# Attention by units of 128 query-head rows in a hybrid decoder block on eight cores

## The chip, the cores and the metric

The kernel runs on the eight NeuronCores of one Trainium2 chip (trn2), cores 0 to 3 on one die and 4 to 7 on the other. Every core runs the same program on its own rows; no core waits for another. The time is the device time of the slowest core in microseconds. Engines: TensorE (PE, with its weight loads PEld), VectorE (DVE), ScalarE (ACT), GpSimd (POOL) and SyncE (SP), which issues all transfers.

## What is computed

One block on x of 1024 rows and 1024 columns, in float32:

```python
h = rms_norm(x, norm_mix)
q, k, v, qi, ki, wi, u, gates = split(h @ w_in)      # 8 query heads of 64, one k and v
q = rms_norm(q per head, q_norm); k = rms_norm(k, k_norm)
score[t, s] = sum_h wi[t, h] * relu(qi[t, h] . ki[s])      # 8 indexer heads
keep the 256 best causal keys of each row t
logits = q . k / 8 - slope[h] * (t - s); p = softmax over the kept keys; a = p @ v
p2 = multiscale_pool(u, w_pool_group) * pool_scale
merged = sigmoid(g_attn) * (a @ w_branch_attn) + sigmoid(g_pool) * (p2 @ w_branch_pool)
x = x + merged @ w_out
h2 = rms_norm(x, norm_ffn)
x = x + (silu(h2 @ w_ffn_gate) * (h2 @ w_ffn_up)) @ w_ffn_down      # 2816 wide
```

## The kernel before

Each core owns 128 rows: four runs (k = 0 to 3) of 32 rows, one from each quarter of the sequence. It computes keys and values of all 1024 positions itself and everything else for its own rows. A product that has to be exact to float32 is made of three: each operand is split into a rounded part (`_hi`, by ScalarE or GpSimd) and a remainder (`_lo`, by DVE or GpSimd).

The weights come as units of 1 MB through a ring of 11 slots (`load_unit`, L321). SP issues the transfer of unit n once unit n - 11 is used. Their order is that of TensorE's use: qi, q, u, gp1, gp0, ga0, ga1 (gate projections), bp, ba (branch projections of pool and attention), four of wo, then 33 of the feed-forward part.

The order on each engine is written out by hand; every engine works its list in order, and semaphores join them. The stages, with the times of core 0:

- Keys, queries of the indexer, scores (to 58 us).
- The search (59 to 102 us): DVE and ScalarE find the 256th best score of each row by 31 bisection steps, one per bit. In each step DVE counts 592 columns (`count_reached`, L1166), ScalarE the other 432 (`count`, L557), and DVE moves the threshold. Between its counts ScalarE does other jobs from a table `beside` (L598): a job waits for its input and so can hold the next count. Beside the search TensorE makes q, u, the transposes of the normalised queries (`turn` of `q_s`, L885), and the gates; GpSimd splits gp0, normalises q and computes the pooled means.
- The selection: DVE turns the threshold into `rank` and then `bias` (L1206, L1209), which holds key minus row where a key is kept and a huge negative value elsewhere.
- The attention (110 to 145 us). A unit is one run k and one group g of four heads, so 4 heads times 32 rows make 128 rows of query heads. Unit (k, g) has 256(k + 1) keys. The units go from k = 3 down. `products` (L907) puts q . k into one of two pairs of PSUM banks, `distances` (L914) adds slope times bias. DVE takes the row maximum, ScalarE the exponential with its row sum, DVE divides the probabilities by the sum (`normed`, L1219), TensorE turns them (`turn_probs`, L920), ScalarE copies them out (`probs_out`, L652), and `values` (L928) multiplies them for two units at once: v is the stationary operand, 64 wide, and 256 columns of turned probabilities move. DVE copies the result to `attn_t` (L1227).
- The pool branch product (`branch("bp", ...)`) stands in two halves at the start of the attention, with six filler matmuls (`keep_busy`, L794) between.
- The merge (145 to 154 us): attention branch, gates, sum, transposes; then the product with wo (`output`, L976), whose parts come from ScalarE (`round_output`, L628) and GpSimd (`output_remainder`, L465).
- The feed-forward part (168 to 279 us): eleven blocks of gate, up and down.

## Time and profile before

| | us |
|---|---|
| Time, median of 3 runs | 282.76 (282.56 to 284.58) |
| Profiled execution, its own time | 280.91 |
| Its span (core 0, the slowest) | 279.1 |
| Spans of the eight cores | 264.1 to 279.1 |

On core 0 TensorE is busy 255.4 us (92% of the span), DVE 205.0 (73%), ScalarE 159.2 (57%) and GpSimd 75.7 (27%). The span is shorter than the time, since the time includes what lies before the first and behind the last instruction. The granted clock is the share of full speed that TensorE was given. Busy times of matmuls overlap by their drains, so the difference of two starts is what a matmul takes in a row of them.

### The profile page before, as it was taken

To read this page: it belongs to the slowest core of one execution; us is meant where nothing else is said; L and a number is where in the kernel's file an instruction comes from. 1 tells how busy PE (TensorE), PEld (TensorE's weight loads), DVE (VectorE), ACT (ScalarE), POOL (GpSimd) and SP (SyncE) were. 2 spreads that over 40 slices of the span, in tenths; PEclk is the share of its full clock that TensorE was granted. 3 is DMA by queue.
4 is the path that set the end of the run, shared out by engine and by line. 5 is a ranking of instruction groups with operands and counts; after the bars stand their busy time and mean duration, and the time that the engine had idled before them with its cause. 6 is when DMAs were issued, how large, how long until landed. Compare 5 with 4: busy or idle time off the path is not lost.

```text
span 279.1 us, 3235 instructions; the slowest of 8 cores (264.1 to 279.1 us)
## 1 busy us (share of the span) xinstructions
PE 255.4 (92%) x1110; PEld 196.9 (71%) x1110; DVE 205.0 (73%) x303; ACT 159.2 (57%) x249; POOL 75.7 (27%) x71
## 2 busy tenths in 40 slices
PE   6787999999599987889787999999999999999995
PEld 6786999759446534465433788888888888888883
DVE  3699846999998997675538656497678669767942
ACT  2454676766677659557172332948646844864640
POOL 2016151078998702954124002000000000000030
PEclk9999999999999999999798888888888888888887
DMA  6987999999989997270003899999999999920001
GB/s 151 308 286 289 291 321 329 321 330 346 337 256 336 295 310 251 53 248 0 2 0 83 248 288 299 305 316 311 309 335 330 317 319 318 337 103 0 2 0 75
DMA packets 10529, 65.27 MB, mean 234 GB/s; under 512 B 1424, under 2 KB 1424, under 8 KB 3472
## 3 DMA queue, kind: packets, MB, share of 16 engines
q1 hardware_dynamic: 10512, 65.06, 73.0%
q8 instruction: 9, 0.15, 0.2%
q14 instruction: 8, 0.07, 0.1%
HBM read 64.53 MB, written 0.52 MB: 233 GB/s over the span
## 4 chain that ended last, share of the span: by engine, by line
PE 60%; DVE 25%; ACT 5%; issue 5%; DMA 3%; SPq 0%; POOL 0%; DVEq 0%; ACTq 0%
DVE reached L1167 9%; PE ps L1032 8%; PE ps L1037 8%; PE ps L1033 8%; PE ps L1012 4%; PE ps L1011 4%; PE ps L1010 4%; PE ps L718 4%; PE ps L937 3%; PE ps L778 3%; PE ps L753 3%; DMA w_key_sb<-w_key 3%; DVE flip_word L1183 2%; DVE threshold L1185 2%; DVE x_sqr L1106 2%
## 5 line engine op out<-in xcount | busy, mean ns | idle before, releaser
L1077 DVE TENSOR_TENSOR ring_lo<-ring,high 128x2048 fp32r<-128x2048 f32 (+1 forms) x33 | 76.7, 2347 | 15.2 <-ACT high L679 15.2
L679 ACT ACTIVATE high<-ring 128x2048 fp32r<-128x2048 f32 x33 | 61.9, 1907 | 4.0 <-PE ps L991 4.0
L1032 PE MATMUL ps<-high,h_hi 128*128 128x512 f32 x88 | 39.2, 445 | 0.0
L1033 PE MATMUL ps<-ring_lo,h_hi 128*128 128x512 f32 x88 | 38.1, 433 | 0.0
L559 ACT ACTIVATE probs<-scores,threshold 128x432 f32<-128x432 f32 x31 | 20.3, 655 | 14.7 <-DVE threshold L1185 13.5
L729 PE MATMUL ps<-ring,h_t 128*128 128x512 f32 x64 | 28.1, 592 | 0.0
L1167 DVE TENSOR_SCALAR_CACHE_REDUCE reached<-scores,threshold 128x592 uint8<-128x592 f32 (+1 forms) x32 | 27.0, 843 | 1.2
L486 POOL TENSOR_TENSOR ring_lo<-ring,high 128x1024 fp32r<-128x1024 f32 x1 | 2.4, 2382 | 93.4 <-ACT high L679 93.4
L778 PE MATMUL ps<-w_key_sb,x_t 128*128 128x192 f32 x128 | 22.7, 330 | 5.1 <-DMA x_t<-x_tiles 2.1
L1037 PE MATMUL ps<-high,h_lo 128*128 128x512 f32 x88 | 26.8, 433 | 0.0
L778 PEld LDWEIGHTS ps<-w_key_sb,x_t 128*128 128x128 f32 x128 | 20.7, 190 | 5.9 <-DMA x_t<-x_tiles 2.5
L707 ACT ACTIVATE act_hi<-ps 128x256 fp32r<-128x256 f32 x11 | 4.2, 384 | 33.5 <-PE ps L718 33.5
L1037 PEld LDWEIGHTS ps<-high,h_lo 128*128 128x128 f32 x88 | 19.2, 218 | 3.9
L1033 PEld LDWEIGHTS ps<-ring_lo,h_hi 128*128 128x128 f32 x88 | 19.3, 219 | 3.4
L1032 PEld LDWEIGHTS ps<-high,h_hi 128*128 128x128 f32 x88 | 19.3, 219 | 3.4
L729 PEld LDWEIGHTS ps<-ring,h_t 128*128 128x128 f32 x64 | 12.0, 190 | 13.6 <-issue 13.4
L1010 PE MATMUL ps<-high,act_hi 128*128 128x512 f32 x44 | 19.1, 435 | 0.0
L1012 PE MATMUL ps<-high,act_lo 128*128 128x512 f32 x44 | 19.1, 433 | 0.0
L1011 PE MATMUL ps<-ring_lo,act_hi 128*128 128x512 f32 x44 | 19.0, 433 | 0.0
L753 PEld LDWEIGHTS ps<-h_t,ring 128*128 128x128 f32 x128 | 18.1, 191 | 1.0 <-issue 0.8
L753 PE MATMUL ps<-h_t,ring 128*128 128x128 f32 (+1 forms) x128 | 18.4, 301 | 0.3 <-issue 0.3
L1106 DVE TENSOR_REDUCE x_sqr<-x_sq 128x128 f32<-128x1024 f32 x8 | 15.3, 1918 | 0.8 <-ACT x_sq L515 0.8
(186 smaller groups left out, 458.2 us busy)
## 6 DMA issues: line engine op xcount, KB each, us to landing
ring<-w_ring SPq DMA_DIRECT2D x55, 1024.0 KB, 7.7
x_t<-x_tiles SPq DMA_DIRECT2D x8, 512.0 KB, 6.0
w_key_sb<-w_key SPq DMA_DIRECT2D x2, 384.0 KB, 5.9
h_t<-x_ext SPq DMA_DIRECT2D x1, 768.0 KB, 10.0
x_own<-x_rows SPq DMA_DIRECT2D x1, 512.0 KB, 7.4
out<-merged SPq DMA_DIRECT2D x2, 256.0 KB, 2.2
inv_count_sb<-inv_count SPq DMA_DIRECT2D x1, 256.0 KB, 15.5
w_group_sb<-w_group SPq DMA_DIRECT2D x1, 256.0 KB, 15.9
```

The lines of the kernel that those rows point to most:

```text
L679: act.activation(high[:, (f + 2) % HIGH, :], ring[:, n % RING, :], ACT.Copy).then_inc(hi_done, 1)
L729: last = nc.tensor.matmul(dst, stationary(c), wide(f"{name}.{c // 4}")[:, c % 4, :], start=c == 0, stop=c == n - 1)
L753: last = nc.tensor.matmul(dst, wide(f"{name}.{c // 4}")[:, c % 4, cols], moving(c), start=c == 0, stop=c == KD - 1)
L778: last = nc.tensor.matmul(ps[:, 4 + t % 3, 0:3 * HD], x_t[:, t % 4, c, :], w_key[:, c, :], start=c == 0, stop=c == KD - 1)
L1010: nc.tensor.matmul(dst, s_hi, m_hi, start=first, stop=False)
L1011: nc.tensor.matmul(dst, s_hi, m_lo, start=False, stop=False)
L1012: return nc.tensor.matmul(dst, s_lo, m_hi, start=False, stop=last)
L1032: nc.tensor.matmul(dst, h2_hi[:, 4 * k + c, :], hi[:, c, :], start=k == 0 and c == 0, stop=False)
L1033: nc.tensor.matmul(dst, h2_hi[:, 4 * k + c, :], lo[:, c, :], start=False, stop=False)
L1037: last = nc.tensor.matmul(dst, h2_lo[:, 4 * k + c, :], hi[:, c, :], start=False, stop=k == 1 and c == 3)
L1077: return nc.vector.tensor_tensor(dst, a, b, ALU.subtract)
L1167: nc.vector.tensor_scalar(reached[:, cols], scores[:, cols], value, first, compare, ALU.add, accum_out=into[:]).then_inc(counted, 1)
```

## The change

- The value product is made for one unit at a time, with the turned probabilities as the stationary operand (128 by 128) and v moving (64 columns). Its result has a query-head row in each partition, so the division by the row sum is applied to it (`scaled`, 128 by 64) instead of to the probabilities. The result is turned back by TensorE (`turn_heads`) and copied to `attn_t`.
- The order of units becomes (3,0), (3,1), (2,0), (2,1), (1,0), (0,0), (1,1), (0,1). The attention branch is made in two parts: over the heads of g = 0, then of g = 1. Its banks change from 0 and 1 to 3 and 1.
- ScalarE does the exponential of unit u + 1 before it copies out the probabilities of unit u. The table load of the exponential is called ahead by a one-element exponential.
- GpSimd rounds the four units of wo as well as making their remainders; ScalarE no longer does.
- The selection and the bias are written in two halves of 512 columns.
- On TensorE the product gp1 goes ahead of the transposes of q_s, the filler matmuls go, and the first distances stand between the halves of the pool branch.
- In the search, ScalarE's jobs stand one step earlier (the gates six), and the copies of `pool_t` move into the last four steps.

```diff
-UNITS = [(k, g) for k in range(K - 1, -1, -1) for g in range(HG)]
+UNITS = [(3, 0), (3, 1), (2, 0), (2, 1), (1, 0), (0, 0), (1, 1), (0, 1)]
+FIRST_GROUP = 1 + max(u for u, (_, g) in enumerate(UNITS) if g == 0)
+OUT_BANKS = (3, 1)
...
+            def output_parts(n):
                 slot = AT[WO[n]] % RING
+                landed(pool, AT[WO[n]])
+                pool.tensor_copy(wo_hi[n], ring[:, slot, :]).then_inc(woh_done, 1)
                 pool.wait_ge(woh_done, n + 1)
                 pool.tensor_tensor(ring_lo[:, slot, :], ring[:, slot, :], wo_hi[n].bitcast(F32), ALU.subtract).then_inc(wol_done, 1)
...
-            beside = {5: lambda: query_half(0), 6: lambda: query_half(1),
-                      17: lambda: queries_high(0), 18: lambda: queries_high(1),
-                      19: lambda: queries_full(0), 20: lambda: queries_full(1),
...
+            beside = {4: lambda: query_half(0), 5: lambda: query_half(1),
+                      16: lambda: queries_high(0), 17: lambda: queries_high(1),
+                      18: lambda: queries_full(0), 19: lambda: queries_full(1),
...
+                      28: lambda: pool_map(0), 29: lambda: pool_map(1),
+                      30: lambda: pool_map(2), 31: lambda: pool_map(3)}
...
+            softmax_exp(0)
+            branch_pool(0)
+            for u in range(len(UNITS)):
+                if u + 1 < len(UNITS):
+                    softmax_exp(u + 1)
+                probs_out(u)
+                if u == 0:
                     branch_pool(1)
...
+            def values(u):
+
+                n = keys_of(u) // P
+                pe.wait_ge(probst_done, u + 1)
+                if u < 2:
+                    pe.wait_ge(bpool_done, u + 1)
+                else:
+                    pe.wait_ge(attn_done, 2 * (u - 1))
+                for c in range(n):
+                    last = nc.tensor.matmul(ps[:, 6 + u % 2, 0:HD], probs_t[:, u % 4, c, :], kv_nat[:, c, HD:2 * HD],
+                                            start=c == 0, stop=c == n - 1)
+                last.then_inc(pv_done, 1)
+
+            def turn_heads(u):
+                pe.wait_ge(scaled_done, u + 1)
+                nc.tensor.transpose(ps[0:HD, 6 + u % 2, P:2 * P], heads_out[:, u % 2, :], ident[:]).then_inc(turned_done, 1)
...
+            values(last_unit)
+            turn_heads(last_unit - 1)
+            pe.wait_ge(attn_done, 2 * FIRST_GROUP)
+            branch("ba", OUT_BANKS[0], 0, attn_chunk, slice(0, 2))
+            turn_heads(last_unit)
+            branch("ba", OUT_BANKS[1], 1, attn_chunk, slice(0, 2))
+            pe.wait_ge(attn_done, 2 * len(UNITS))
+            branch("ba", OUT_BANKS[0], 0, attn_chunk, slice(2, 4)).then_inc(ba_first, 1)
+            branch("ba", OUT_BANKS[1], 1, attn_chunk, slice(2, 4))
...
+            def scaled(u):
+                dve.wait_ge(pv_done, u + 1)
                 dve.wait_ge(ri_done, u + 1)
-                nc.vector.tensor_scalar(probs[:, u % 2, 0:W], probs[:, u % 2, 0:W], row_inv[:, u:u + 1], None,
-                                        ALU.mult).then_inc(normed_done, 1)
...
+                nc.vector.tensor_scalar(heads_out[:, u % 2, :], ps[:, 6 + u % 2, 0:HD], row_inv[:, u:u + 1], None,
+                                        ALU.mult).then_inc(scaled_done, 1)
```

TensorE at the start of the attention, before (`bias` times `spread` are the distances, `ring` times `pool_t` the pool branch, `ones` the filler):

```order
L764 MATMUL ps<-ring,pool_t 128x512 [waits w_landed3,threshold_done,upad_done]
L764 MATMUL ps<-ring,pool_t 128x512
L764 MATMUL ps<-ring,pool_t 128x512 [waits w_landed4]
L764 MATMUL ps<-ring,pool_t 128x512
L797 MATMUL ps<-ones 128x128 x6
L917 MATMUL ps<-bias,spread 128x512 [waits bias_done,spread_done]
L917 MATMUL ps<-bias,spread 128x512 x3
L764 MATMUL ps<-ring,pool_t 128x512 x4
L718 MATMUL ps<-ident,probs 128x128 [waits gattn_done,normed_done]
L718 MATMUL ps<-ident,probs 128x128 x7
```

The same place now, up to the first value product:

```order
L765 MATMUL ps<-ring,pool_t 128x512 [waits w_landed4]
L765 MATMUL ps<-ring,pool_t 128x512
L918 MATMUL ps<-bias,spread 128x512 [waits bias_done]
L918 MATMUL ps<-bias,spread 128x512
L765 MATMUL ps<-ring,pool_t 128x512 x4
L918 MATMUL ps<-bias,spread 128x512 [waits bias_done]
L918 MATMUL ps<-bias,spread 128x512
L719 MATMUL ps<-ident,probs 128x128 [waits gattn_done,ex_done]
L719 MATMUL ps<-ident,probs 128x128 x7
```

The filler is gone, the first unit's distances stand ahead of the second half of the pool branch, and the transposes wait for the exponential alone.

TensorE behind the product u, before and now (`ring` times `h_t` 128x512 is gp1, `ident` with `q_s` the transposes of the queries):

```order
L753 MATMUL ps<-h_t,ring 128x192 [waits w_landed5] x4
L718 MATMUL ps<-ident,q_s 128x128 [waits relu_done,qs_done]
L718 MATMUL ps<-ident,q_s 128x128 x7
L729 MATMUL ps<-ring,h_t 128x512 [waits w_landed6]
L729 MATMUL ps<-ring,h_t 128x512 x3
```

```order
L754 MATMUL ps<-h_t,ring 128x192 [waits w_landed5] x4
L730 MATMUL ps<-ring,h_t 128x512 [waits w_landed6,relu_done]
L730 MATMUL ps<-ring,h_t 128x512 x3
L730 MATMUL ps<-ring,h_t 128x512 [waits w_landed7]
L730 MATMUL ps<-ring,h_t 128x512 x3
L719 MATMUL ps<-ident,q_s 128x128 [waits qs_done]
L719 MATMUL ps<-ident,q_s 128x128 x7
```

The transposes, for which ScalarE's copies of `q_st` wait inside the search, moved behind gp1.

## Rows read from the trace of the kernel before

**Rows 1.** Spans of the cores and their mean granted TensorE clock.

```profile
core 0: 279.1 us, clock 0.906
...
core 3: 264.1 us, clock 0.994
...
core 7: 277.7 us, clock 0.890
```

**Rows 2.** Windows, core 0: stretch, length, busy time (count) by engine, clock, DMA share, GB/s.

```profile
core 0: us, PE busy (x) PEld busy (x) DVE busy (x) ACT busy (x) POOL busy (x), PEclk, DMA share, GB/s
136.00:138.00 2.00, 2.00 (x6) 0.73 (x4) 0.00 (x0) 0.00 (x0) 0.00 (x0) 0.50 0.00 0
168.00:279.00 111.00, 107.82 (x424) 88.98 (x422) 79.26 (x58) 63.64 (x55) 4.79 (x3) 0.81 0.71 230
```

**Rows 3.** Windows, core 7.

```profile
112.00:145.00 33.00, 31.97 (x120) 19.47 (x119) 16.67 (x30) 18.89 (x27) 16.27 (x5) 0.81 0.44 145
190.00:200.00 10.00, 10.00 (x46) 8.15 (x45) 8.85 (x8) 7.28 (x7) 0.00 (x0) 0.98 0.99 324
```

**Rows 4.** Waits of TensorE, core 0, 100 to 172 us: total, times, longest.

```profile
PE ps L718 <- DVE probs L1224: 3.6, 2, 1.8
...
PE ps L718 <- DVE merged L1264: 1.5, 1, 1.5
PE ps L937 <- ACT probs_t L657: 1.0, 3, 0.5
```

**Rows 5.** Timeline, core 0, TensorE: start, duration, line, count, idle time before and its releaser.

```profile
114.12 3.59 PE L764 MATMUL ps<-ring,pool_t 128*128 128x512 f32 x8
119.47 1.09 PE L718 MATMUL ps<-ident,probs 128*128 128x128 f32 x8 [1.75 <-DVE probs L1224]
...
123.96 1.94 PE L937 MATMUL ps<-probs_t,kv_nat 128*64 128x256 f32 x8
...
154.44 0.54 PE L987 MATMUL ps<-high,merged_hi 128*128 128x512 f32 x1
```

**Rows 6.** Timeline, core 0, DVE.

```profile
108.49 1.22 DVE L1209 SCALAR_TENSOR_TENSOR bias<-rank,key_minus_row 128x1024 fp32r<-128x1024 f16 x1
113.86 1.23 DVE L1215 TENSOR_REDUCE row_max<-ps 128x1 f32<-128x1024 f32 x1 [4.15 <-PE ps L917]
...
116.75 2.67 DVE L1224 TENSOR_SCALAR probs<-probs,row_inv 128x1024 f32<-128x1024 f32 x1
```

**Rows 7.** Timeline, core 0, ScalarE.

```profile
116.63 1.11 ACT L649 ACTIVATE probs<-ps,neg_max 128x1024 f32<-128x1024 f32 x1
...
120.60 1.03 ACT L657 ACTIVATE probs_t<-ps 128x1024 f32<-128x1024 f32 x1 [1.79 <-PE ps L718]
```

**Rows 8.** Timeline, core 0, GpSimd.

```profile
75.11 1.89 POOL L407 CAST gate_hi<-ring 128x2048 fp32r<-128x2048 f32 x1
...
94.19 2.35 POOL L462 TENSOR_TENSOR q_st<-q_f,q_st 64x1024 fp32r<-64x1024 f32 x1 [0.17 <-POOL k_lo L458]
...
114.36 4.51 POOL L468 TENSOR_TENSOR ring_lo<-ring,wo_hi 128x2048 fp32r<-128x2048 f32 x1
```

**Rows 9.** Chain that ended last, core 0: start, time on the chain, line, count.

```profile
39.26 1.69 PE ps L838 x16
...
41.11 1.79 PE ps L753 x16
```

**Rows 10.** Timeline, core 7, TensorE.

```profile
83.15 8.58 PE L729 MATMUL ps<-ring,h_t 128*128 128x512 f32 x16
...
122.04 1.77 PE L797 MATMUL ps<-ones 128*128 128x128 f32 x12
123.55 1.32 PE L917 MATMUL ps<-bias,spread 128*128 128x512 f32 x4
```

**Rows 11.** Timeline, core 7, ScalarE, the 17th count.

```profile
87.72 0.66 ACT L559 ACTIVATE probs<-scores,threshold 128x432 f32<-128x432 f32 x1 [0.52 <-DVE threshold L1185]
```

**Rows 12.** Timeline, core 7, DVE.

```profile
114.87 1.23 DVE L1209 SCALAR_TENSOR_TENSOR bias<-rank,key_minus_row 128x1024 fp32r<-128x1024 f16 x1
```

**Rows 13.** Waits of TensorE, core 7, 115 to 172 us.

```profile
PE ps L718 <- DVE probs L1224: 0.9, 1, 0.9
```

More of the change, by code:

```diff
@@ L470, in _ @@
             pool.wait_ge(ql_done, 1)
-            pool.wait_ge(bias_done, 1)
-            output_remainder(0)
-            output_remainder(1)
+            used(pool, "gp0.0")
+            output_parts(0)
+            pool.wait_ge(bias_done, 2)
+            pool.wait_ge(group_done, 1)
+            output_parts(1)
             pool.wait_ge(gpool_done, 4)
@@ L914, in distances @@
             def distances(u):
+                pe.wait_ge(bias_done, 1 if keys_of(u) <= HALF else 2)
                 for span in spans(u):
@@ L952, in _ @@
             pe.wait_ge(upad_done, 2 * G)
[L953 removed]
+            pe.wait_ge(spread_done, NH)
             branch("bp", 6, 0, lambda c: pool_t[:, c, :]).then_inc(bp_first, 1)
[L955 to L957 removed]
             distances(0)
+            branch("bp", 7, 1, lambda c: pool_t[:, c, :])
             distances(1)
[L960 to L970 removed]
+            last_unit = len(UNITS) - 1
+            for u in range(len(UNITS)):
+                turn_probs(u)
+                if u + 2 < len(UNITS):
+                    products(u + 2)
+                    distances(u + 2)
+                if u >= 1:
+                    values(u - 1)
+                if u >= 2:
+                    turn_heads(u - 2)
+            values(last_unit)
[7 more added lines that the diff above has]
+            branch("ba", OUT_BANKS[1], 1, attn_chunk, slice(2, 4))
             def turn_merged(j):
                 pe.wait_ge(merged_done, j + 1)
[L974 removed]
+                turn(ps[:, 2 * j, :], merged[:, j * HALF:(j + 1) * HALF], 4).then_inc(mt_done, 1)
             def output(j, k, between=None):
@@ L1204, in _ @@
             dve.wait_ge(select_step, 3)
-            nc.vector.scalar_tensor_tensor(rank[:], rank[:], above[:], sign_out[:], ALU.is_gt, ALU.add).then_inc(select_step, 1)
-            dve.wait_ge(select_step, 4)
-            nc.vector.scalar_tensor_tensor(bias[:], rank[:], PENALTY, key_minus_row[:], ALU.mult,
-                                           ALU.min).then_inc(bias_done, 1)
+            for half in range(2):
+                cols = slice(half * HALF, (half + 1) * HALF)
+                nc.vector.scalar_tensor_tensor(rank[:, cols], rank[:, cols], above[:], sign_out[:, cols], ALU.is_gt,
+                                               ALU.add).then_inc(select_step, 1)
+                dve.wait_ge(select_step, 4 + half)
+                nc.vector.scalar_tensor_tensor(bias[:, cols], rank[:, cols], PENALTY, key_minus_row[:, cols], ALU.mult,
+                                               ALU.min).then_inc(bias_done, 1)
@@ L1244, in remainder @@
+            row_maximum(0)
+            row_maximum(1)
+            for u in range(len(UNITS)):
+                inverse(u)
+                if u + 2 < len(UNITS):
+                    row_maximum(u + 2)
+                if u >= 1:
+                    scaled(u - 1)
+                if u >= 2:
+                    attn_out(u - 2)
+            scaled(len(UNITS) - 1)
+            attn_out(len(UNITS) - 2)
+            attn_out(len(UNITS) - 1)
             def remainder(f, cols=slice(0, UNIT)):
```

145 lines of the change are left out of this document (46 added, 99 removed).

## The prediction, made before the change was run

> **What bounds the kernel now.** I read the spans and clocks of all cores first. They differ by 15 us [rows 1]: core 3 ran at a granted clock of 0.994 and took 264.1 us, core 0 at 0.906 took 279.1, core 7 at 0.890 took 277.7. So a stretch at a lower clock costs a core about 14 us, and the time is that of whichever core pays most. Two kinds of core pay. Core 0 is limited late: 1.00 up to the attention, 0.81 through the whole feed-forward part, where TensorE is busy 107.8 of 111 us [rows 2]. Core 7 is limited early: 0.81 in the attention, with TensorE busy 32.0 of 33 us, and it gets full clock back near 190 us [rows 3]. (1.00 is the level of 2.4 GHz, 0.50 that of 1.2 GHz; 0.81 is neither.)
>
> Then the waits of TensorE on core 0 from 100 to 172 us [rows 4]: 3.6 us for normalised probabilities, 1.5 for the merged rows, 1.0 for turned probabilities. The timelines say why. DVE writes the bias by 109.7 and then sits 4.15 us until the first distance products arrive [rows 6], since TensorE is still at the pool branch and the filler. Its normalising multiply takes 2.67 us [rows 6] because GpSimd's 4.51 us remainder, begun at 114.36, is running [rows 8]; both end at about the same moment. From there to the end of the kernel TensorE is back to back, so what the attention and merge stage saves before the first product with wo (154.44 on core 0 [rows 5]) arrives at the end, and nothing of the feed-forward part changes.
>
> **The change on a core at full clock in the attention (core 0).**
> - *Start of the attention.* The filler goes, the first distances stand right behind the first pool-branch half, and the copies of pool_t stand in the search. The pool copies, two products and the half branch are then done before the bias, so the bias decides. It is written in halves: four DVE instructions of 512 columns for two of 1024. A 1024-column one takes 1.22 us [rows 6]; half of it plus a start cost of 0.1 is 0.7, four make 2.9 where two took 2.5: the bias comes at 110.1, not 109.7. Bounds: 0 and +0.6. Distances then start at 110.15. The second branch half (3.59 with its drain [rows 5], 3.43 in issue) and the second distances (0.5) follow, so TensorE is free for the first transposes at about 114.5; the exponentials of unit 0 are done by then (row maximum 1.23, negation 0.15, exponential 1.11 and its sum 0.19 [rows 6, 7] after 110.65 is 113.4). It was 119.47 [rows 5]. **5.0 us gained.**
> - *Between the first transposes and the attention branch.* The normalising multiplies go from the path, and with them the later wait of 1.8 (the other half of the 3.6), and about 1.0 for turned probabilities goes since a unit's value products now stand one unit later. New: ScalarE does the exponential of unit 1 before it copies out unit 0. That is distances at 114.55, maximum and negation 1.4, exponential 1.3, copy 1.03 [rows 6, 7], or 118.3, while TensorE has run out at 116.5: 1.8 us of wait. The last three units wait in turn for their predecessor's copy to attn_t, about 1.5 in all against 0.7 before. Value work: 40 instructions on 256 columns took 0.24 each (1.94 for eight [rows 5]), 9.7 us. Now it is 80 on 64 columns. Sixteen on 8 columns took 1.69 and sixteen on 128 took 1.79 [rows 9], so 0.106 to 0.112 each, 8.5 to 8.9. I take 8.7: 1.0 less. Eight transposes of heads at 0.14 add 1.1. Sum: 1.8 + 1.0 - 1.8 - 0.8 + 1.0 - 1.1, or 0.1. Some hand-overs of 0.2 each, at which TensorE stood ready for a copy, go too; I take **0.6**, with bounds of 0 and 2.
> - *Merge.* Both branch halves are done before the merged rows are turned, and DVE's first feed-forward remainder no longer stands locked behind GpSimd; the 1.5 us wait goes [rows 4], but TensorE then waits for the rounded rows where the last branch product stood (0.3 net). **1.2 gained.**
>
> That is 6.8 us, 279.1 to 272.3. In this execution core 0 also ran at 1.2 GHz for a while (0.50 of full from 136 to 138 us [rows 2]); I leave that in.
>
> *GpSimd* takes the four roundings, 1.89 each [rows 8], 7.6 in all, and ScalarE loses them. The first pair starts when q_st is done (94.19 + 2.35 = 96.5) and ends 6.4 later at 103.0, ahead of DVE's selection; the second waits for the bias; all are done at about 133, well ahead of the output product. DVE's ops in the attention read PSUM and were not held by GpSimd before (the row maximum of 113.86 kept its 1.23 us past the start of a remainder at 114.36 [rows 6, 8]). So I cost it at nothing; if the first pair slipped by 1 us or more it would hold a selection step by up to 4.5. The rule for this lies in the Trainium skill, SBUF — State Buffer, "Who interferes with whom": the port pair of DVE and GpSimd is an exclusive lock held for a whole instruction. By that rule, the trace agrees: 2.67 us where the multiply ended with GpSimd's remainder.
>
> *Weights.* The pool branch's two slots are freed about 3.5 us earlier and those of the attention branch about as much earlier as the stage itself; the order on SP is unchanged, so no transfer becomes late.
>
> **The change on a core limited early (core 7).** Here TensorE was never idle, so a shorter chain gives little. Gone are the filler (122.04 to 123.55 [rows 10]: 1.5), a wait of 0.9 for normalised probabilities [rows 13], 1.0 of value work (1.2 at this clock) and 0.3 of merge wait. New are the head transposes (1.4) and the wait behind unit 0 (1.3, worked as above from 127.5). Sum: 3.9 - 2.7, or **1.2 us gained**.
>
> There is a stall as well. The query transposes now stand behind gp1, whose product takes 8.4 us [rows 10], and the copies of q_st stand one search step earlier. TensorE began gp1 at 83.15, behind eight transposes of 1.09 [rows 5]; now it begins gp1 at 82.1, reaches the transposes at 90.5 and ends them at 91.6; ScalarE, in order, would start its next count at 87.72 [rows 11] and starts it at 92.3. The search, and the bias, are 4.6 us later, with the halves 4.9: 116.1 [rows 12] becomes 121.0. TensorE arrives at the distances at 122.04, so it is covered by 1.0 us. If that cover were gone, it would cost the overrun, at most 4.9 us.
>
> **Sum.** Core 0 gives 272.3, core 7 276.5. The early-limited core sets the time: 280.91 - 279.1 = 1.8 lies around the span, so 278.3 us against the profiled execution's 280.91. The median of the runs, 282.76, stands 1.85 above that execution; which cores are limited differs between runs, and I carry half of it: **279.2 us**.
>
> **Rivals.**
> 1. *Early-limited core decides* (forecast). For: core 7 is within 1.4 us of the slowest now [rows 1]. Against: one execution shows it. 278.0 to 282.0. Chance 0.57.
> 2. *Only late-limited cores decide.* If in most runs the clock falls at or behind the attention, as on core 0, the whole gain arrives: 282.76 - 6.8 = 276.0, and some 1.5 less with the 1.2 GHz spell gone, 274.5. Against: core 7's row. Chance 0.32.
> 3. *The cover of the search fails.* Where the limit ends between the query transposes and the distances, ScalarE's stall has been paid (4.6) but TensorE is early. It decides from 1 us of overrun on; all of it eats the early core's gain: 276.5 + 3.9, time 282.2 by the profiled execution, no change by the median. Chance 0.05.
> 4. *Slower: the early limit stays.* A denser attention could keep the early core at 0.81 after 190 us. The feed-forward part takes about 107.6 us at 0.81 and 96.5 at full clock, so the 85 us behind 190 would cost 8.8: 276.5 + 8.8 + 1.8 = 287.1. It is slower by 1% from some 40 us of longer limit on. For: core 0 stayed at 0.81 to the end [rows 2]. Against: core 7 was as busy and got its clock back [rows 3]. Chance 0.06. The Trainium skill (TensorE: Matmul & The Clock Gate, Part 1) has a limiter that takes a whole die to 13/16 once three of its cores do dense matmuls, for as long as the load lasts. By that rule this would happen; the trace disagrees, as core 3 of the same die as core 0 ran at 0.994.
>
> **Numbers.** Range 273.8 to 282.4: it takes in rival 2 and the upper end of rival 1 and leaves out rival 4. A measurement tells about 1% from no change: 2.8 us, below 279.9 or above 285.6. Faster: all of rival 2 and some 0.3 of rival 1's 0.57, 0.62. Same 0.32. Slower 0.06.
>
> **What would show it.** Distances right behind the bias on a full-clock core, near 110.2; first transposes near 114.5; one 1.8 us wait before the second; 0.11 us per value instruction; output product 7 us earlier there than 154.44, 1 us earlier on an early-limited core, where one count is delayed by 4.6 us. Wrong would be: a selection op of DVE beside a running GpSimd op, a cost of more than 0.12 per value instruction, half clock in the attention, or no early-limited core.

## The result: 265.4 us, with no core at 0.81

| | before | changed |
|---|---|---|
| Median | 282.66 (4 runs, 280.77 to 284.58) | 265.44 (4 runs, 265.12 to 266.99) |
| Profiled execution, own time | 280.91 | 265.12 |
| Spans of the eight cores | 264.1 to 279.1 | 260.0 to 263.3 |
| Lowest mean clock of a core | 0.883 | 0.979 |

The ratio is 0.943, with a 95% interval of 0.935 to 0.952: 17 us faster, where I had forecast 3.5. The spans and clocks, profiled execution of the changed kernel:

```profile
core 0: 262.6 us, clock 0.980
...
core 3: 263.3 us, clock 0.987
...
core 5: 260.3 us, clock 0.987
...
core 7: 263.0 us, clock 0.981
```

Against [rows 1] the two kinds of slow core are gone. Core 0 took 279.1 us and core 7 took 277.7; now no core is over 263.3, and none is under 0.979. The windows of core 3, the slowest (columns as in [rows 2]):

```profile
113.50:116.50 3.00, 3.00 (x5) 1.21 (x4) 0.49 (x2) 1.69 (x3) 2.92 (x2) 0.50 0.00 0
141.00:143.50 2.50, 2.50 (x4) 0.84 (x3) 0.23 (x2) 0.52 (x1) 0.00 (x0) 0.50 0.00 0
145.00:262.00 117.00, 113.14 (x493) 87.93 (x491) 90.83 (x69) 69.22 (x60) 4.82 (x3) 1.00 0.76 255
```

The feed-forward part runs at 1.00, TensorE as busy as before (113 of 117 us; 107.8 of 111 at 0.81 in [rows 2]). Core 3 has two spells at 0.50 (1.2 GHz): behind the wait for the bias, and at the start of the attention branch. Such spells are not new (core 0 had one at 136 us before [rows 2]), but here they fall on rows of branch products.

**Start of the attention**, TensorE of core 3, then of core 5, which had no such spell:

```profile
105.60 3.60 PE L765 MATMUL ps<-ring,pool_t 128*128 128x512 f32 x8
111.85 0.73 PE L918 MATMUL ps<-bias,spread 128*128 128x512 f32 x2 [2.65 <-DVE bias L1220]
112.42 5.29 PE L765 MATMUL ps<-ring,pool_t 128*128 128x512 f32 x8
117.14 1.03 PE L918 MATMUL ps<-bias,spread 128*128 128x512 f32 x2
118.01 1.04 PE L719 MATMUL ps<-ident,probs 128*128 128x128 f32 x8
...
121.92 1.06 PE L719 MATMUL ps<-ident,probs 128*128 128x128 f32 x8 [1.82 <-ACT probs_t L661]
```

```profile
112.06 0.73 PE L918 MATMUL ps<-bias,spread 128*128 128x512 f32 x2 [2.65 <-DVE bias L1220]
112.62 3.59 PE L765 MATMUL ps<-ring,pool_t 128*128 128x512 f32 x8
115.66 1.02 PE L918 MATMUL ps<-bias,spread 128*128 128x512 f32 x2
116.52 1.03 PE L719 MATMUL ps<-ident,probs 128*128 128x128 f32 x8
...
122.38 1.89 PE L939 MATMUL ps<-kv_nat,probs_t 128*128 128x64 f32 x16
```

The distances follow the bias at once, and core 5 is at its transposes 4.46 us later; core 3 needs 6.16, since the second branch half takes 5.29 us instead of 3.59. The wait behind unit 0 is 1.82 us, and a value instruction takes 1.89/16 = 0.118 us with the drain of the last, 0.11 without. The bias is written in halves (DVE of core 3):

```profile
108.92 0.75 DVE L1216 SCALAR_TENSOR_TENSOR rank<-rank,above,probs 128x512 f16<-128x512 f16 x1
109.71 0.69 DVE L1220 SCALAR_TENSOR_TENSOR bias<-rank,key_minus_row 128x512 fp32r<-128x512 f16 x1
...
111.10 0.69 DVE L1220 SCALAR_TENSOR_TENSOR bias<-rank,key_minus_row 128x512 fp32r<-128x512 f16 x1
```

Four instructions, 2.87 us. The wait for the bias and the other waits of TensorE, core 3, 100 to 172 us, against [rows 4]:

```profile
PE ps L918 <- DVE bias L1220: 2.6, 1, 2.6
PE ps L719 <- ACT probs_t L661: 1.8, 1, 1.8
...
PE ps L998 <- ACT merged_hi L686: 0.8, 1, 0.8
```

The 3.6 us for divided probabilities and the 1.5 for merged rows are gone. At the end of the attention, core 3 and core 5:

```profile
140.54 3.54 PE L765 MATMUL ps<-ring,attn_t 128*128 128x512 f32 x4
...
150.65 0.48 PE L998 MATMUL ps<-high,merged_hi 128*128 128x512 f32 x1 [0.78 <-ACT merged_hi L686]
```

```profile
139.01 1.88 PE L765 MATMUL ps<-ring,attn_t 128*128 128x512 f32 x4
...
147.45 0.47 PE L998 MATMUL ps<-high,merged_hi 128*128 128x512 f32 x1 [0.78 <-ACT merged_hi L686]
```

Four branch products take 3.54 us at half clock, 1.88 at full clock: the two spells cost core 3 some 3.4 us in all (1.70 and 1.66).

**Cores that were never at 0.81, stage by stage** (medians over these cores of the profiled execution, us; each column from the starts and ends in the timelines; the kernels in the lower rows are the experiments below):

| kernel (cores) | bias ready at | to first transposes | to attention branch | to first wo product | to the end | span |
|---|---|---|---|---|---|---|
| before (4) | 111.4 | 9.7 | 23.9 | 9.6 | 111.9 | 267.0 |
| changed (8) | 111.4 | 4.5 | 22.7 | 9.7 | 112.7 | 261.5 |
| changed, core 5 alone | 112.0 | 4.5 | 22.5 | 8.4 | 112.8 | 260.3 |
| units and merge alone (2) | 110.9 | 8.7 | 20.8 | 8.8 | 113.2 | 262.4 |
| all but the units (2) | 110.8 | 8.0 | 28.3 | 7.5 | 112.7 | 267.3 |
| all but the start, again (8) | 110.5 | 4.6 | 20.9 | 9.9 | 112.8 | 258.7 |

At full clock the change is worth 5.5 us. The other 12 are the limit to 0.81 that did not come. The question of the experiments is therefore what keeps it away.

### The profile page after: what moved, and what is told of

Its sections match the earlier page's. It is cut to its first block, busy times and chain, and to the rows that moved or that the text cites. A ratio compares the mean times of both kernels' runs of the same rounds, so it can differ in the third digit from the quotient of the medians.

```text
span 263.3 us, 3327 instructions; the slowest of 8 cores (260.0 to 263.3 us)
## 1 busy us (share of the span) xinstructions
PE 243.6 (93%) x1146; PEld 188.9 (72%) x1146; DVE 196.3 (75%) x313; ACT 152.2 (58%) x246; POOL 82.4 (31%) x75
## 4 chain that ended last, share of the span: by engine, by line
PE 59%; DVE 25%; issue 5%; ACT 5%; DMA 3%; POOL 1%; SPq 0%; DVEq 0%; ACTq 0%
DVE reached L1175 10%; PE ps L1040 7%; PE ps L1041 7%; PE ps L1045 6%; PE ps L779 6%; PE ps L765 5%; PE ps L1018 4%; PE ps L1019 4%; PE ps L1020 4%; PE ps L939 3%; PE ps L754 3%; PE ps L719 3%; DMA x_t<-x_tiles 3%; DVE flip_word L1191 2%; DVE threshold L1193 2%
## 5 line engine op out<-in xcount | busy, mean ns | idle before, releaser
L1085 DVE TENSOR_TENSOR ring_lo<-ring,high 128x2048 fp32r<-128x2048 f32 (+1 forms) x33 | 74.5, 2279 | 11.8 <-ACT high L680 11.8
L1040 PE MATMUL ps<-high,h_hi 128*128 128x512 f32 x88 | 35.8, 406 | 0.0
L1041 PE MATMUL ps<-ring_lo,h_hi 128*128 128x512 f32 x88 | 34.7, 394 | 0.0
L779 PE MATMUL ps<-w_key_sb,x_t 128*128 128x192 f32 x128 | 25.0, 356 | 4.8 <-DMA x_t<-x_tiles 2.9
L779 PEld LDWEIGHTS ps<-w_key_sb,x_t 128*128 128x128 f32 x128 | 23.4, 210 | 5.3 <-DMA x_t<-x_tiles 3.2
L1045 PE MATMUL ps<-high,h_lo 128*128 128x512 f32 x88 | 24.1, 395 | 0.0
L1045 PEld LDWEIGHTS ps<-high,h_lo 128*128 128x128 f32 x88 | 16.5, 187 | 4.0
L1041 PEld LDWEIGHTS ps<-ring_lo,h_hi 128*128 128x128 f32 x88 | 16.5, 188 | 3.5
L1040 PEld LDWEIGHTS ps<-high,h_hi 128*128 128x128 f32 x88 | 16.5, 188 | 3.5
L1020 PE MATMUL ps<-high,act_lo 128*128 128x512 f32 x44 | 17.3, 394 | 0.0
```

The lines of the kernel that those rows point to most:

```text
L779: last = nc.tensor.matmul(ps[:, 4 + t % 3, 0:3 * HD], x_t[:, t % 4, c, :], w_key[:, c, :], start=c == 0, stop=c == KD - 1)
L1020: return nc.tensor.matmul(dst, s_lo, m_hi, start=False, stop=last)
L1040: nc.tensor.matmul(dst, h2_hi[:, 4 * k + c, :], hi[:, c, :], start=k == 0 and c == 0, stop=False)
L1041: nc.tensor.matmul(dst, h2_hi[:, 4 * k + c, :], lo[:, c, :], start=False, stop=False)
L1045: last = nc.tensor.matmul(dst, h2_lo[:, 4 * k + c, :], hi[:, c, :], start=False, stop=k == 1 and c == 3)
L1085: return nc.vector.tensor_tensor(dst, a, b, ALU.subtract)
```

## The experiments

I call two neighbouring cores (0 and 1, 2 and 3, 4 and 5, 6 and 7) a pair, and a pair limited where its mean clock is below 0.94; in all executions both cores of a limited pair lay under 0.92, those of the others above 0.96. Since the limit is the subject, I count it in every execution. "Full clock" is the median span of the cores of pairs that were not limited, in all executions of a kernel. Batches ran on five chips, called A to E, each with the kernel before beside it.

The four parts of the change are made apart: the **search lists** (gp1 ahead of the query transposes, ScalarE's jobs earlier, `pool_t` copies in the search), the **start** (no filler, distances between the branch halves), **wo on GpSimd**, and the **units** (new attention and merge). The bias in halves and the early call of the exponential's table are in none of e1 to e4, e9 and e14, and in all others. The two cores of a pair are limited together, and the four pairs of an execution share one chip, so the counts below are of fewer independent cases than they look.

### One part at a time (chip A)

Search lists alone, on the kernel before (with the changed table `beside`):

```diff
+            streamed("gp1", ps[:, 1, :], own)
             pe.wait_ge(qs_done, 2)
             turn(pair(4), q_s[:].rearrange("p h o d -> p (h o d)"), NH).then_inc(qt_done, 1)
-            streamed("gp1", ps[:, 1, :], own)
```

> The kernel before with the change to the lists of the search alone: on TensorE gp1 goes ahead of the transposes of the queries, ScalarE's jobs stand one step earlier (the gates six) and the copies of pool_t move into the last counts. Theory A (the 0.81 clock goes with the work before the attention: before, TensorE is busy 16.8 of the 20 us from 60 to 80, after it is busy 20.0): no core shows 0.81 and the time is 265 to 269 us. Theory B (it goes with the attention and merge): cores at 0.81 stay and the time is 279 to 283 us. Theory C (no single part: it takes the sum): 279 to 283 us here and in the three kernels beside it.

Start alone, on the kernel before (the wait for the threshold ahead of the pool branch goes too):

```diff
             branch("bp", 6, 0, lambda c: pool_t[:, c, :]).then_inc(bp_first, 1)
-            keep_busy(7, 6)
...
             distances(0)
-            distances(1)
             branch("bp", 7, 1, lambda c: pool_t[:, c, :])
+            distances(1)
```

> The kernel before with the start of the attention alone changed: no filler matmuls, the first distances between the halves of the pool branch, the second distances behind them; the bias stays in one piece and all else stays. Theory A and theory B with the value products as its cause: cores at 0.81 stay, 279 to 283 us, about 1 us less than before on cores that start the attention at full clock. Theory D (the filler is what brings the limit on, twelve more matmuls in each core at the same moment): no core at 0.81 and 265 to 269 us.

wo on GpSimd alone, on the kernel before:

```diff
-                act.activation(wo_hi[n], ring[:, AT[WO[n]] % RING, :], ACT.Copy).then_inc(woh_done, 1)
...
+                pool.tensor_copy(wo_hi[n], ring[:, slot, :]).then_inc(woh_done, 1)
```

> The kernel before with the four roundings of wo moved from ScalarE to GpSimd, where they follow the query's remainder and the bias. My prediction costs it at nothing: same time within 1%, 280 to 284 us, cores at 0.81 stay, and DVE's selection ends at the same time as before relative to the last count. If GpSimd's work held DVE's selection, the bias comes up to 4.5 us later.

Units and merge alone, on the kernel before (with `values`, `turn_heads`, `scaled` and the two-part attention branch of the change; the roundings stay in ScalarE's loop over units):

```diff
-UNITS = [(k, g) for k in range(K - 1, -1, -1) for g in range(HG)]
+UNITS = [(3, 0), (3, 1), (2, 0), (2, 1), (1, 0), (0, 0), (1, 1), (0, 1)]
...
                 if u == 0:
                     branch_pool(1)
+                if u == 2:
+                    round_output(2)
+            round_output(3)
```

> The kernel before with the new attention and merge alone: single units with stationary probabilities, sums divided into the output, the exponential of unit u + 1 ahead of the copy of unit u, the attention branch in two parts; the roundings of wo stay on ScalarE, the search and the start of the attention stay as before. Theory B (the 0.81 clock goes with the attention): no core at 0.81, 264 to 268 us. Theories A and D: cores at 0.81 stay, 277 to 283 us. On a core at full clock from the attention on, the stretch from the first transposes of probabilities to the attention branch shrinks by 0 to 2 us.

| | median (runs) | pairs limited | full clock |
|---|---|---|---|
| before | 282.60 (19) | 57 of 76 | 266.9 |
| e1 search lists | 280.91 (10) | 34 of 40 | 265.1 |
| e2 start | 284.37 (5) | 16 of 20 | 268.4 |
| e3 wo on GpSimd | 283.60 (4) | 10 of 16 | 268.8 |
| e4 units and merge | 280.93 (12) | 30 of 48 | 262.4 |

No part takes the limit away: theories A, B and D fall, and C (it takes the sum) is left. At full clock the units gain 4.5 us, the search lists 1.8, and the other two lose 1.5 and 1.9 (each on 8 or 12 cores), where I had expected the start to gain 1 and wo to cost nothing. From the first transposes to the attention branch the units take 3.1 us less (23.9 to 20.8), more than the 0 to 2 expected. The loss of e3 has its rows. DVE and GpSimd of core 2:

```profile
125.84 4.75 DVE L1217 TENSOR_SCALAR probs<-probs,row_inv 128x768 f32<-128x768 f32 x1
130.51 0.15 DVE L1215 RECIPROCAL row_inv<-row_sum 128x1 f32<-128x1 f32 x1
130.70 2.06 DVE L1217 TENSOR_SCALAR probs<-probs,row_inv 128x768 f32<-128x768 f32 x1
```

```profile
125.68 4.50 POOL L470 TENSOR_TENSOR ring_lo<-ring,high 128x2048 fp32r<-128x2048 f32 x1
130.12 2.23 POOL L468 CAST wo_hi<-ring 128x2048 fp32r<-128x2048 f32 x1
```

The multiply that divides the probabilities (0.75 us on 1024 columns elsewhere in this trace) takes 4.75 us on 768, as long as GpSimd's remainder beside it, and the next ends 0.4 us behind the cast. In the changed kernel DVE's multiply is `scaled`, which reads PSUM and is 64 columns wide, and nothing is held. So my "nothing" for GpSimd is right for the whole change and wrong for that part by itself. The Trainium skill (SBUF — State Buffer, "Who interferes with whom") calls the port pair of the two engines an exclusive lock; by that rule, these rows agree.

### All but one (chip B)

Each is the changed kernel with one of the four edits above turned back: e5 the units (e4's), e6 the search lists (e1's), e8 wo (e3's), and e7 the start:

```diff
             branch("bp", 6, 0, lambda c: pool_t[:, c, :]).then_inc(bp_first, 1)
+            keep_busy(7, 6)
             distances(0)
+            distances(1)
             branch("bp", 7, 1, lambda c: pool_t[:, c, :])
-            distances(1)
```

> The changed kernel with the attention and merge of before (two units at a time, probabilities divided, value product with v stationary); search lists, start of the attention, bias in halves and wo on GpSimd stay changed. No single part took the 0.81 clock away: of the pairs of neighbouring cores (0 and 1, 2 and 3, 4 and 5, 6 and 7) the single parts left 34 of 40, 16 of 20, 10 of 16 and 30 of 48 limited, the changed kernel 0 of 16. Theory U (the attention by single units is needed, since with it alone the share was the lowest but one): limited pairs come back in at least half of the cases, 279 to 283 us. Theory S (the search lists with wo on GpSimd do it together, by what TensorE and GpSimd do from 80 to 112 us): no limited pair, 267 to 270 us.

> The changed kernel with the search lists of before: the transposes of the queries ahead of gp1, ScalarE's jobs at their old steps, the copies of pool_t behind the selection. Theory U: few or no limited pairs, 264 to 268 us. Theory S: limited pairs as before, some of them from 85 us on as in the kernel with wo on GpSimd alone, 278 to 284 us.

> The changed kernel with the filler matmuls back between the pool branch halves, and the first two distances between them and the second half as before. Theory G (the long rest of TensorE ahead of the bias, 8.1 of 12 us busy from 100 to 112 and half clock behind it, is what keeps the limit off): limited pairs come back, 275 to 281 us. If the filler is nothing to the limit: none limited and the time is 264 to 267 us, with 1 to 2 us less where the half clock of the second branch half (5.29 us for eight matmuls, 3.59 at full clock) goes and 1 to 2 us more for the later transposes.

> The changed kernel with the four roundings of wo back on ScalarE. Theory W (moving them takes load off the attention, where ScalarE and TensorE step up together): limited pairs come back, 278 to 283 us. Otherwise none is limited and the time is 265 to 268 us: ScalarE has 7.7 us more work, 1.9 of it before the first exponential and 1.9 behind unit 2, so 0 to 2 us later at the output product.

| | median (runs) | pairs limited | full clock |
|---|---|---|---|
| before | 285.89 (7) | 24 of 28 | 266.1 |
| e5 all but the units | 283.56 (5) | 12 of 20 | 268.3 |
| e6 all but the search lists | 280.94 (5) | 11 of 20 | 262.1 |
| e7 all but the start | 263.06 (4) | 2 of 16 | 259.2 |
| e8 all but wo on GpSimd | 266.25 (4) | 0 of 16 | 261.9 |

The picture turns. With the units or the search lists turned back the limit is there, in 12 and 11 of 20 pairs; with the start or wo turned back it is in 2 of 16 and in none (theories G and W fall, U and S are each half right). And the start costs: without it the kernel takes 259.2 us at full clock, where the changed kernel took 261.9 in the executions of the result (2.4 less on one chip, below).

### Two parts, and filler (chip C)

e9 is the kernel before with the edits of e1 and e4. e10, on the changed kernel:

```diff
             branch("bp", 6, 0, lambda c: pool_t[:, c, :]).then_inc(bp_first, 1)
+            keep_busy(7, 6)
             distances(0)
```

e11, on e6, then e12, on e5:

```diff
+            keep_busy(1, 14)
             pe.wait_ge(qs_done, 2)
```

```diff
+            keep_busy(4, 4)
             pe.wait_ge(attn_done, 2 * K)
...
+            keep_busy(4, 6)
             turn_merged(0)
```

> The kernel before with two parts alone: the search lists and the attention by single units with its merge. Each of the two is needed (all but the units: 12 of 20 pairs limited; all but the search lists: 11 of 20), the start of the attention and wo on GpSimd are not (2 of 16 and 0 of 16). Theory Q+V (these two are enough): at most 2 in 16 pairs limited and 264 to 268 us. Rival (the bias in halves or the early call of the exponential's table, the only things that all kernels without a limit at 146 us share beside them, counts too): limited pairs from about 146 us in a third or more of the cases, 277 to 281 us.

> The changed kernel with the six filler matmuls back behind the first half of the pool branch, and the distances in their new order. The filler keeps TensorE from its rest ahead of the bias: the first distances at the same time, the second branch half 3.6 us instead of 5.3, so 1.5 to 2 us less than the changed kernel: 262.5 to 264.5 us, and by up to 0.5 less than the kernel with filler and old order (263.06). If the half clock ahead of the attention is what keeps the limit off, limited pairs come back and it is 275 to 280 us.

> The changed kernel with the search lists of before (where pairs were limited from 83 to 88 us on, 6 to 13 us behind a 3.2 us wait of TensorE for the normalised queries) and 14 filler matmuls in that wait. Theory I (a rest of TensorE followed by back-to-back work brings the limit on): with the rest filled at most 2 of 16 pairs are limited and the time is 263 to 267 us. Theory L (the load counts, not the rest): as many limited pairs as without the filler or more, 280 to 284 us.

> The changed kernel with the attention and merge of before (12 of 20 pairs limited, from 152.7 to 155.2 us on) and filler matmuls in its last two waits: four ahead of the attention branch (0.7 us) and six ahead of the transposes of the merged rows (1.5 us). Theory I: few or no limited pairs, 267 to 271 us. Theory L or a cause further back: limited pairs in half of the cases or more, 282 to 285 us.

| | median (runs) | pairs limited | full clock |
|---|---|---|---|
| before | 281.12 (11) | 26 of 44 | 266.9 |
| e9 search lists and units | 280.03 (6) | 8 of 24 | 259.1 |
| e10 changed, with filler | 281.42 (8) | 11 of 32 | 260.6 |
| e11 old lists, filler in the query wait | 282.59 (4) | 5 of 16 | 262.7 |
| e12 old attention, filler in the merge | 285.03 (6) | 9 of 24 | 269.6 |

On this chip limited pairs came to every kernel, in e10 too, which differs from e7 and the changed kernel by one position each. So the limit is a matter of chance, per pair and execution, and the chance seems to depend on the chip as well. I had expected otherwise of e9 (at most 2 of 16 pairs) and e10 (none). An execution of e9 to e11 with a limited pair takes 280 to 284 us, one without 262 to 267; near a half share the median falls on either side. Against 26 of 44 before, e11 and e12 settle nothing: filler in a wait may help or not. That e9 came under 263 us twice in six and at 280 in the others is this, not a cost of the kernel.

At full clock e9 and e10 do tell something. The wait of 1.82 us behind unit 0 stands in e10 as in the changed kernel, while with both distances ahead of the second branch half the same wait is (e14, core 2):

```profile
112.25 1.17 PE L923 MATMUL ps<-bias,spread 128*128 128x512 f32 x4 [1.08 <-DVE bias L1225]
113.26 3.59 PE L771 MATMUL ps<-ring,pool_t 128*128 128x512 f32 x8
116.69 1.04 PE L725 MATMUL ps<-ident,probs 128*128 128x128 f32 x8
...
118.94 1.07 PE L725 MATMUL ps<-ident,probs 128*128 128x128 f32 x8 [0.16 <-ACT probs_t L664]
```

The exponential of unit 1 needs the second distances; put behind the branch half, they make it late, and the copy of unit 0 stands behind it on ScalarE. So of the 2.4 to 2.7 us that the start costs, the new order of the distances is up to 1.6 (22.5 us in e10 against 20.9 in e15, from first transposes to attention branch). The rest goes with the missing filler: three of eight cores of the changed kernel ran the second branch half at half clock, none of e10 and e15, which keep the filler.

### The same kernels side by side (chip D)

The changed kernel, e9, e7 and e6 again, unchanged.

> The changed kernel itself, again. Theory K (the limit is a property of the kernel: the search lists and the units take away the places at 83 to 88 and 146 to 155 us where it sets in): no limited pair in at least nine of ten cases, 264 to 267 us. Theory L (a lottery with a share that the kernel lowers without taking it away, as 11 of 32 with filler says): limited pairs in 5 to 40 of 100 cases, single executions of 280 to 284 us among others of 263 to 266, and the median on either side.

> The kernel before with the search lists and the units with their merge alone, again. Without a limited pair 262 to 263 us, as its cores at full clock took a median of 259.1 us against 261.9 of the changed kernel. Theory L: limited pairs in 10 to 40 of 100 cases, as in the kernels beside it that hold both parts.

> The changed kernel with the filler and the order of distances of before, again. Without a limited pair 261.5 to 263.7 us, 2 to 3 us less than the changed kernel beside it, since the bias comes at the same time and the spell of half clock behind it is gone. Theory L: the same share of limited pairs as the changed kernel.

> The changed kernel with the search lists of before, again. Theory K: limited pairs in about half of the cases, all from 83 to 88 us on, and few in the changed kernel beside it. Theory L with one share for all kernels: the same share here as in the three beside it.

| | median (runs) | pairs limited | full clock |
|---|---|---|---|
| before | 282.66 (11) | 23 of 44 | 266.4 |
| e13 changed | 265.42 (6) | 1 of 24 | 261.2 |
| e14 search lists and units | 268.13 (6) | 3 of 24 | 259.2 |
| e15 all but the start | 262.42 (6) | 0 of 24 | 258.9 |
| e16 all but the search lists | 282.62 (8) | 12 of 32 | 262.5 |

The changed kernel repeats its 265.4 us; one of six executions had a limited pair and took 276.54. On one chip, 1 of 24 stands against 12 of 32 without the search lists, and by execution one of six against all eight: they take the share down. Theory K holds on this chip; the one limited pair, and chip C, say that the share is lowered and not zero. The best kernel of all is e15, the changed kernel with filler and old order of distances: 262.42 us (261.22 to 263.34), 3.0 less than the changed kernel beside it and 20.2 less than before. Its one bad execution in ten (289.27 us, two pairs limited) was on chip B.

Core 1 of e16 shows a whole limit, from its start to its end (windows, columns as in [rows 2]):

```profile
77.00:83.50 6.50, 6.50 (x20) 3.15 (x19) 6.01 (x20) 4.46 (x15) 6.34 (x4) 1.00 1.01 391
84.00:145.00 61.00, 58.10 (x243) 39.93 (x241) 38.14 (x110) 34.74 (x75) 40.45 (x29) 0.81 0.57 177
145.00:246.00 101.00, 100.22 (x384) 79.46 (x384) 72.09 (x58) 55.01 (x47) 2.41 (x2) 0.81 0.91 288
248.00:276.00 28.00, 25.56 (x112) 19.98 (x111) 19.41 (x16) 14.99 (x13) 2.40 (x1) 1.00 0.04 15
```

and TensorE of the same core what lay ahead of it:

```profile
63.77 9.43 PE L752 MATMUL ps<-h_t,ring 128*128 128x192 f32 x57
76.44 1.09 PE L717 MATMUL ps<-ident,q_s 128*128 128x128 f32 x8 [3.25 <-POOL q_s L436]
77.38 7.21 PE L728 MATMUL ps<-ring,h_t 128*128 128x512 f32 x16
```

A wait of 3.25 us for the normalised queries, then the transposes, gp1 and gp0 back to back; 7 us into them (6 into gp1) the clock falls to 0.81, on core 0 within 0.2 us of the same moment, and comes back at 247 us with TensorE fully busy. With the changed lists gp1 stands in that wait.

### Is it the wait? (chip E)

e17 is e6 again and e18 is e11 again, to have the pair on one chip.

> The changed kernel with the search lists of before, as control for the kernel beside it: 30 to 60 of 100 pairs limited, from 83 to 88 us on, 280 to 284 us.

> The same with 14 filler matmuls in the wait of TensorE for the normalised queries. Theory I (the rest ahead of back-to-back work brings the limit on): at most 1 in 10 pairs limited, 264 to 268 us, though gp1, gp0 and all behind stand as in the control. Theory L (load, not rest): the same share as the control or more, 280 to 284 us.

| | median (runs) | pairs limited | full clock |
|---|---|---|---|
| before | 282.74 (11) | 34 of 44 | 266.4 |
| e17 old lists | 273.85 (6) | 3 of 24 | 262.5 |
| e18 old lists, filler | 266.35 (6) | 0 of 24 | 262.9 |

The wait is filled (core 3 of e18):

```profile
72.70 3.29 PE L796 MATMUL ps<-ones 128*128 128x128 f32 x28
76.12 1.09 PE L717 MATMUL ps<-ident,q_s 128*128 128x128 f32 x8
77.05 7.03 PE L728 MATMUL ps<-ring,h_t 128*128 128x512 f32 x16
```

The control missed what I had expected of it, 30 to 60 of 100 pairs: it had 3 of 24. The counts lean to the wait (theory I), but 0 of 24 against 3 of 24 can be chance (5 of 16 against 11 of 20 before compares two chips), and theory L is not excluded. Nor does every limit come behind a long rest: in e12 one sets in at 47 us on cores 4 and 5, and in the 9 us ahead of it core 4 has no wait over 0.3 us. That a rest ahead of back-to-back work brings the limit on stays a likely reading, not a shown one.

### Where the limit sets in

In the profiled executions the start of the limit can be read on each core. It came at three places: early (33 to 47 us, in the key products and the products behind them; 2 pairs), in the middle (83 to 88 us; 6 pairs) and late (146 to 155 us, in the attention branch and the first wo products; 16 pairs). By part:

| place | kernels with the old part | kernels with the changed part |
|---|---|---|
| middle, by search lists | 6 of 36 pairs | 0 of 44 |
| late, by attention and merge | 13 of 24 | 3 of 56, all in e4 |

(A pair limited at one place is still limited at the later ones, which takes some pairs out of the second row.) In the profiles each of the two parts goes with an empty place: the search lists with the middle one, the units, e4 apart, with the late one. That would be why neither alone showed it: e1 kept 34 of 40, with all four profiled pairs limited from 147 to 150 us, and the kernel of e6 was limited in the middle in two of its three profiles and not at all in the third.

The executions without a profile say that it is less clean. A late limit runs to the end and leaves a pair at 0.89 to 0.91 (e4: 272 to 275 us); one that sets in early or in the middle leaves it at 0.87 to 0.89 and costs 3 to 5 us more (e6, e16: 276 to 282 us). Read like this, an estimate from the mean clock and span of each core:

- e1, search lists alone: all 34 limited pairs are late.
- e4, units alone: 20 of its 30 limited pairs are late and 10 earlier. So the units alone lower the late place (20 of the 38 pairs not limited earlier, against 34 of 40 in e1) and do not empty it.
- e9 and e10, both parts, on chip C: 18 of the 19 limited pairs are early or middle, though the search lists are the new ones. Which of the two places it was, no profile shows. Both parts change work behind 59 us, so neither reaches the early place.
- e13 and e14, both parts, on chip D: all four limited pairs are late (270.5 to 274.1 us).

What else helps at the late place is open: e6, e16 and e17 have the old search lists and by this reading no late pair, and e4 ran on chip A alone.

## Why the prediction was wrong

**The step that failed** is the sum's last: "Core 0 gives 272.3, core 7 276.5. The early-limited core sets the time." It carried the limit of 0.81 over from one kernel to the other as if it were a property of the core. It is one of the kernel and of chance. Before, 52 to 86 of 100 pairs are limited, by the chip, and every execution on the five chips had at least one, which is enough to set the time; the changed kernel had 1 limited pair in 40. So 12 of the 17 us are none of the waits that I summed. Why the limit seldom sets in now is shown only as far as the parts, the search lists and the units (without the one 12 of 32 pairs against 1 of 24 on chip D, without the other 12 of 20 against 0 and 2 of 16 on chip B). What in them does it stays open. That such a core pays some 14 us stood in my text (13 over all executions on chip A, 279.9 against 266.9), as the price of a stretch that stays. None of my rivals was that the limit goes; "no early-limited core" stood among the signs of being wrong, without a time. I had weighed that it could last longer (rival 4), though the signs of a lottery lay in [rows 1 to 3]: cores with the same program limited late, early, and not at all. My range ended at 273.8, just below what the gain gives on a late-limited core (272.3 + 1.8).

What I expected of an early-limited core (1.2 us, a stalled count) could not be read, since the profile has no such core.

Step by step, on the cores at full clock:

- *Start of the attention, 5.0 gained*: 9.7 to 4.5 us from the bias to the first transposes, 5.2 gained. The size is right, and two of its parts: the halves cost 2.87 us (2.9 forecast), and the distances follow the bias by 0.06. What it was credited to is in part wrong. I put it to the missing filler, the new place of the distances and the copies of pool_t in the search; e15 keeps the filler and the old order and is at its transposes as soon, 4.6 us behind the bias. TensorE of its core 2:

```profile
106.50 1.50 PE L798 MATMUL ps<-ones 128*128 128x128 f32 x12
109.41 1.17 PE L918 MATMUL ps<-bias,spread 128*128 128x512 f32 x4 [1.41 <-DVE bias L1222]
110.41 3.60 PE L765 MATMUL ps<-ring,pool_t 128*128 128x512 f32 x8
113.84 1.04 PE L719 MATMUL ps<-ident,probs 128*128 128x128 f32 x8
```

  With the pool_t copies in the search the filler is over 1.4 us ahead of the bias, so it costs nothing. The units alone bring the stage from 9.7 to 8.7 us (the transposes no longer wait for divided probabilities), and with the search lists it is 4.6. The bias came at the same time as before (111.4, both medians). What I missed is what the idle time does next: TensorE waits 2.65 us for the bias, and on three of the eight cores (0, 3 and 7) the next eight branch products run at half clock, 1.7 us lost. I had named half clock in the attention as what would be wrong, without a price.
- *First transposes to attention branch, 0.6 gained (0 to 2)*: 1.2. The new wait of 1.8 us is there to the hundredth (1.82), the values cost 0.11 each. What I costed as given, that the exponential of unit 1 must delay the copy of unit 0, is a choice of the start part: with both distances together the wait is 0.16 and the stage 20.9 us.
- *Merge, 1.2 gained*: 9.6 to 8.4 us on core 5, 1.2 gained; in the median 9.7, nothing gained, since on most cores the first four branch products run at half clock (3.54 us instead of 1.88).
- *Feed-forward part unchanged*: 0.8 us longer. The same 88 products of each form take 3 to 4 ns more, before (core 3) and changed (core 5):

```profile
L1032 PE MATMUL ps<-high,h_hi 128*128 128x512 f32 x88 | 35.4, 403 | 0.0
L1033 PE MATMUL ps<-ring_lo,h_hi 128*128 128x512 f32 x88 | 34.4, 391 | 0.0
```

```profile
L1040 PE MATMUL ps<-high,h_hi 128*128 128x512 f32 x88 | 35.7, 406 | 0.0
L1041 PE MATMUL ps<-ring_lo,h_hi 128*128 128x512 f32 x88 | 34.7, 395 | 0.0
```

  It shows in every kernel with the new attention or the changed lists whose profile has cores at full clock (112.7 to 113.2 against 111.9); I have no cause for it.
- *GpSimd at nothing*: right with the units (261.9 at full clock in e8 and in the changed kernel), wrong by 1.9 us without them, where DVE still divides probabilities of full width.
- *Sum at full clock*: 6.8 forecast, 5.5 measured.

## What to carry to other kernels

Where cores of one program differ by 5% at different granted clocks, count the limited cores over many executions before pricing anything: the share is what the time hangs on, and an edit that moves it is worth more than all the waits it removes. Find from the profiles where in the program the limit sets in, and test parts together as well as alone: here the search lists and the units each left most pairs limited alone, and the changed kernel with both had 1 in 40, though two kernels with both had a third of theirs on chip C. Put the kernels that you compare on one chip, since one kernel had 12 of 32 pairs limited on chip D and 3 of 24 on chip E. And before filler is taken out, price what runs behind the rest that it fills: here eight products at half clock on three of eight cores, 1.7 us; where TensorE waits behind the filler anyway, it costs nothing.

## What the runs showed of the hardware

- The limit to 0.81 takes two neighbouring cores at a time, within 0.3 us of each other (each counted from its own start, 24 profiled pairs), and need not take the others of the die with them: in the kernel before core 0 ran at 0.906 and core 3 of the same die at 0.994 [rows 1]. Where a profiled limit began early enough to end within the kernel it lasted 158 to 164 us (16 cores), with TensorE busy to its end. It can also last longer or come again: in the execution of e7 at 289.27 us, and in one of the kernel before beside it at 290.80, a pair had a mean clock of 0.81 or 0.82 over its whole span of 287 to 289 us. No profile shows one of these. The Trainium skill (TensorE: Matmul & The Clock Gate, Part 1) has a limiter that takes a whole die to 13/16 once three of its cores run dense matmuls and holds it while the load lasts. The level agrees. The whole die and the duration do not, nor does it set in whenever the load is there: all eight cores ran the feed-forward part of the changed kernel's profile at 1.00, core 3 with TensorE busy 113 of 117 us, and in all executions 39 of 40 pairs kept a mean clock above 0.96.
- The share of limited pairs differs from batch to batch, and each batch ran on one chip: without the search lists 12 of 32 pairs were limited on chip D and 3 of 24 on chip E, where the kernel before had more (34 of 44 against 23 of 44).
